# Second-block attentions of a two-block transformer: both heads of a pair per slot, loops written out

**Trace summary.** One profiled execution on the slowest core, in us unless ns is written; L12 is line 12 of the kernel. 1 busy time (PEld: TensorE's weight loads), 2 busy tenths in 40 slices (PEclk: granted clock), 3 DMA queues, 4 the chain that ended last, 5 costly groups with the idle time before them and its releaser, 6 DMA issues.

```text
span 3321.1 us, 64719 instructions
## 1 busy us (share of the span) xinstructions
PE 3191.9 (96%) x26594; PEld 3036.0 (91%) x26594; DVE 1973.3 (59%) x3268; ACT 1589.7 (48%) x2723; POOL 418.8 (13%) x541
## 2 busy tenths in 40 slices
PE   8999999999999999999999999999999999988998
PEld 7889997899999999999999986899999999975898
DVE  5965569645555455665357625584577536765554
ACT  4654456544444444454245535453355424554544
POOL 0000040000000000231001502250013200130000
PEclk9999999999999999999999999999999999998999
DMA  6335482467877776554355521343455435530353
GB/s 246 109 115 183 161 259 90 158 241 287 304 302 293 281 272 242 201 188 150 116 181 182 193 98 32 105 158 114 161 193 188 151 128 192 185 126 0 113 190 105
DMA packets 106059, 580.71 MB, mean 175 GB/s; under 512 B 17105, under 2 KB 29521, under 8 KB 52858
## 3 DMA queue, kind: packets, MB, share of 16 engines
q1 hardware_dynamic: 89376, 489.54, 41.8%
q0 software_dynamic: 13568, 84.91, 6.9%
q10 hardware_dynamic: 2842, 2.34, 0.3%
HBM read 575.08 MB, written 11.04 MB: 176 GB/s over the span
## 4 chain that ended last, share of the span: by engine, by line
PE 82%; DVE 9%; ACT 4%; POOL 2%; issue 1%; DMA 1%; ACTq 0%; SPq 0%; POOLq 0%; DVEq 0%
PE PS L981 73%; DVE CONV L2117 3%; DVE WL L1790 2%; PE PS L1252 2%; PE PS L1022 2%; PE PS L1231 2%; POOL TMP L889 1%; PE PS L1143 1%; PE PS L1241 1%; ACT WH L1366 1%; DMA TMP<-in_w_mod 1%; PE PS L1137 1%; ACT PT L1612 0%; DVE RSTD L1809 0%; DVE NMX L2019 0%
## 5 line engine op out<-in xcount | busy, mean ns | idle before, releaser
L1790 DVE TENSOR_TENSOR WL<-RAW,WH 128x1024 fp32r<-128x1024 f32 (+1 forms) x1018 | 1155.8, 1138 | 890.4 <-ACT WH L1366 884.5
L981 PE MATMUL PS<-UH,WH 128*128 128x256 f32 (+1 forms) x5536 | 1533.7, 283 | 23.8 <-DVE TMP L2177 7.8
L981 PE MATMUL PS<-UL,WH 128*128 128x256 f32 (+1 forms) x5536 | 1519.6, 281 | 0.0
L981 PE MATMUL PS<-UH,WL 128*128 128x256 f32 (+1 forms) x5536 | 1519.5, 281 | 0.0
L1366 ACT ACTIVATE WH<-RAW 128x1024 fp32r<-128x1024 f32 (+1 forms) x1018 | 982.7, 968 | 861.3 <-PE PS L981 837.5
L981 PEld LDWEIGHTS PS<-UH,WH 128*128 128x128 f32 x5536 | 1035.5, 190 | 40.7 <-issue 17.6
L981 PEld LDWEIGHTS PS<-UL,WH 128*128 128x128 f32 x5536 | 1036.3, 190 | 0.7
L981 PEld LDWEIGHTS PS<-UH,WL 128*128 128x128 f32 x5536 | 1033.2, 189 | 0.0
L981 PE MATMUL PS<-HIDH,WH 128*128 128x256 f32 (+1 forms) x2112 | 545.6, 279 | 0.0
L981 PE MATMUL PS<-HIDH,WL 128*128 128x256 f32 (+1 forms) x2112 | 543.9, 278 | 0.0
L981 PE MATMUL PS<-HIDL,WH 128*128 128x256 f32 (+1 forms) x2112 | 543.8, 278 | 0.0
(11 more groups left out here) (210 smaller groups left out, 2434.2 us busy)
## 6 DMA issues: line engine op xcount, KB each, us to landing
RAW<-in_w_gu SPq DMA_DIRECT2D x255, 1024.0 KB, 4.9
RAW<-in_w_dn SPq DMA_DIRECT2D x168, 704.0 KB, 4.1
MRAW<-in_w_mod POOLq DMA_DIRECT2D x36, 1024.0 KB, 6.9
TMP<-in_w_mod POOLq DMA_DIRECT2D x36, 1024.0 KB, 9.7
RAW<-in_w_in SPq DMA_DIRECT2D x30, 1024.0 KB, 8.4
RAW<-in_w_na SPq DMA_DIRECT2D x20, 1024.0 KB, 4.9
RAW<-in_w_o SPq DMA_DIRECT2D x12, 1024.0 KB, 5.0
RAW<-in_w_proj SPq DMA_DIRECT2D x8, 1024.0 KB, 4.9
```

Of the source, the lines that this page charges most:

```text
L981: last = pe.matmul(ps[:, a:b], w, m[:, a:b], start=first and a == 0, stop=final and b == n)
L1790: dve.tensor_tensor(WL[slot][:, 0:hi - lo], RAW[:, p.raw(s), lo:hi], WH[slot][:, 0:hi - lo].bitcast(F32), ALU.subtract).then_inc(s_lo, 1)
```

**Timings so far.**

| what | before |
|---|---|
| time, median of three | 3327.27 us |
| span of the profiled execution | 3321.1 us |
| TensorE busy over the span | 3191.9 us (96%) |
| VectorE, ScalarE busy | 1973.3 us (59%), 1589.7 us (48%) |
| "na": last product before it ends, first product after it begins | about 1973.3, 2117.0 us |
| "wa": the same | about 2959.2, 3082.2 us |
| bias add, 128x256 (VectorE) | 432 ns |
| maximum over 512, over 256 keys (VectorE) | 690, 420 ns |
| inverse, scaling of 128x64 (VectorE) | 153, 284 ns |
| exponential over 512, over 256 keys, and reading its sum (ScalarE) | 680, 470, 200 ns |
| copy of turned weights, 512, 256 (ScalarE) | 600, 380 ns |
| splitting of four output tiles (ScalarE, VectorE) | 597, 692 ns |

**Reference program.**

```python
def second_block(x, c, ctx, ...):
    for i in range(DEPTH):                 # DEPTH = 2
        h_lat = ffn_sublayer(h_lat, ...); h_ctx = ffn_sublayer(h_ctx, ...)
        u_lat, u_ctx = modulate(h_lat, ...), modulate(h_ctx, ...)
        if i % N_MIXERS == 0:              # "na": 16 heads of keys and values; context queries too
            y_lat, y_ctx = neighborhood_attention(u_lat, u_ctx, na_w_qkv[j], na_w_o[j], na_rpb[j], ctx_needed)
        else:                              # "wa": 4 heads of keys and values, rotary turn, sink logit
            y_lat, y_ctx = window_gqa(u_lat, u_ctx, wa_w_qkv[j], wa_w_o[j], wa_sinks[j], ctx_needed)
        h_lat = layer_norm_2(ALPHA_2 * h_lat + m_lat[5] * y_lat, ...)
        h_lat = ffn_sublayer(h_lat, ...)
...
        # latent queries see the window's keys (with bias or mask) and all 256 context keys
        p = jax.nn.softmax(jnp.concatenate([s_win, s_ctx], axis=-1), axis=-1).astype(v.dtype)
        o = (jnp.einsum('bhcqij,bicjhd->bcqhd', p_win, v_r)
             + jnp.einsum('bhcqk,bkhd->bcqhd', p_ctx, vc))
...
    # context queries (first layer alone) see the 256 context keys
    s = jnp.einsum('bqhgd,bkhd->bhgqk', qg, kc).astype(jnp.float32)
```

**Change tried.** Both heads of a pair are worked on in one slot of 128 queries. The two score products take rows 0 to 63 and 64 to 127 of queries and keys as they lie, each into a bank of its own, so the zeroed copies and GpSimd's work on them go. Bias, maximum, sink, sums, inverse and scaling are one VectorE instruction for two heads; exponentials and copies stay one per head. PSUM holds two slots' scores (four banks), one slot of turned weights (two banks) and one of outputs. Loops are written out; the values of "na" from the third pair on are turned between the slots, and so are the last four rotary turns of "wa". The bias of a pair is loaded in one DMA, two pairs ahead, into a buffer used elsewhere for other things, and masked by one GpSimd instruction.

The core of the diff (of the engines' attention functions mostly the new lines):

```diff
-            NB = sb("NB", [P, 2, 2, SEQ], where=region)
-            QS2 = sb("QS2", [P, 2, T2], where=region)
             SB2 = sb("SB2", [P, 4, T2], where=region)
-            PT2 = sb("PT2", [P, 2, T2], where=region)
-            OS2 = sb("OS2", [P, 4, P], where=region)
+            PT2 = sb("PT2", [P, 4, T2], where=region)
+            OS2 = sb("OS2", [P, 2, 4, P], where=region)
 
...
-        PS = [ctx.enter_context(nc.psum_tensor(f"PS{b}", [P, 512], F32)) for b in range(8)]
+        PSA = ctx.enter_context(nc.psum_tensor("PS", [P, 8, 512], F32))
+        PS = [PSA[:, b, :] for b in range(8)]
...
-                a.qs, a.sbf, a.pt, a.os = QS2, SB2, PT2, OS2
                 first_v = 16 if name == "na" else 10
-                a.vsrc = a.vdst = [QKV[:, first_v + v, :] for v in range(values)]
-                if name == "na":
-                    a.keysof = lambda it, grp, c0, n: QKV[:, bass.ds(8 + it, 1), c0:c0 + n].rearrange("p a t -> p (a t)")
-                    a.valuesof = lambda it, grp, nt, col: QKV[0:nt, bass.ds(16 + it, 1), col:col + HD]\
-                        .rearrange("p a t -> p (a t)")
-                else:
-                    a.keysof = lambda it, grp, c0, n: QKV[:, 8 + grp, c0:c0 + n]
-                    a.valuesof = lambda it, grp, nt, col: QKV[0:nt, 10 + grp, col:col + HD]
+                a.vsrc = [QKV[:, first_v + v, :] for v in range(values)]
+                a.chunk = (lambda it: it) if name == "na" else (lambda it: it // 4)
+                a.key0, a.value0 = 8, first_v
+                a.total = nq * groups * inner
...
+        def value_at(a, v):
+
+            return len(a.qts) * (v - 2) + 3
+
+        def out_at(a, it):
+
+            return len(a.qts) * (it + 1) + 1
+
+        def turned_bank(r):
+            return PS[1 + 2 * (r % 2)][:, 0:SEQ] if r < ROPE_EARLY else PS[7][:, SEQ:T2]
+
+        def window_bias_of(it):
+            return TMP[:, 2 * (it % 2):2 * (it % 2) + 2, :]
...
-                    sp.wait_ge(s_pc, ph["naqkv"].p0)
-                    with sp.Fori(0, a.inner) as it:
-                        for half in range(2):
-
-                            sp.wait_ge(s_sb, a.unit0 + it * a.units - a.units + half * len(a.qts) + 2)
-                            sp.dma_start(NB[:, :, half, :], na_bias[it][:, :, :, half, :].rearrange("r q a k -> (r q) a k"))\
-                                .then_inc(s_nbd[half], 16)
+                    sp.wait_ge(s_ul, KC * (U_IDX["naqkv.1"] + 1))
+                    for it in range(a.inner):
+                        if it >= 2:
+                            sp.wait_ge(s_sb, a.unit0 + len(a.qts) * (it - 2) + 2)
+                        sp.dma_start(window_bias_of(it), na_bias[it].rearrange("r q a h k -> (r q) a (h k)"))\
+                            .then_inc(s_nbd[it % 2], 16)
...
-            def stage_queries(a, it, half, src, c0, n):
-
-
-                reach(pool, s_sc, a.unit0 + it * a.units - (0 if half else a.units // 2))
-                r = slice(HD * half, HD * half + HD)
-                pool.tensor_copy(a.qs[r, half, 0:n], src[r, bass.ds(it, 1), c0:c0 + n]
-                                 .rearrange("p a t -> p (a t)")).then_inc(s_stq, 1)
...
+                        pe.wait_ge(s_rope, r - 1 if r < ROPE_EARLY else r)
+                    pe.matmul(turned_bank(r), CST[:, C_PERM:C_PERM + P], QKV[:, ROPE[r], 0:SEQ],
                               start=True, stop=True).then_inc(s_rsw, 1)
...
-                def scores(it, u, grp):
-                    half, qt, k0, nk, _ = unit_of(a, u)
-                    q0, nq = a.qts[qt]
-                    if qt == 0:
-                        pe.wait_ge(s_stq, 2 * (a.it0 + it) + half + 1)
-                    reach(pe, s_ex, freed(a, it, u, 3))
-                    pe.matmul(PS[u % 3][0:nq, 0:nk], a.qs[:, half, q0:q0 + nq], a.keysof(it, grp, k0, nk),
-                              start=True, stop=True).then_inc(s_sc, 1)
...
+                def value(v):
+                    if v < 2:
+                        bank = PS[4 + v]
+                    else:
+                        bank = PS[7]
+                        pe.wait_ge(s_atl, a.it0 + v - 2)
+                    for j, (c, nt) in enumerate(a.vt):
+                        last = pe.transpose(bank[:, j * P:(j + 1) * P], a.vsrc[v][:, c:c + nt], IDENT)
+                    last.then_inc(s_vt, 1)
+
+                def scores(g):
+                    it, qt = divmod(g, n)
+                    k0, nk, _ = seen_by(a, qt)
+                    if g >= 2:
+                        pe.wait_ge(s_ex, a.unit0 + g - 1)
+                    if name == "wa" and qt == 0 and it >= 4:
+                        pe.wait_ge(s_rope, ROPE_EARLY + it - 3)
+                    for half in range(2):
+                        r = slice(HD * half, HD * half + HD)
+                        last = pe.matmul(PS[2 * (g % 2) + half][:, 0:nk], QKV[r, it, qt * P:(qt + 1) * P],
+                                         QKV[r, a.key0 + a.chunk(it), k0:k0 + nk], start=True, stop=True)
+                    last.then_inc(s_sc, 1)
+
+                def turn(g):
+                    k0, nk, tiles = seen_by(a, g % n)
+                    pe.wait_ge(s_ex, a.unit0 + g + 1)
+                    if g:
+                        pe.wait_ge(s_pt, a.unit0 + g)
+                    else:
+                        pe.wait_ge(s_vs, a.kv0 + 2)
+                    for half in range(2):
+                        for x, j in enumerate(tiles):
+                            c = a.vt[j][0] - k0
+                            last = pe.transpose(PS[4 + half][:, x * P:(x + 1) * P], SB2[:, 2 * (g % 2) + half, c:c + P], IDENT)
                     last.then_inc(s_tp, 1)
 
+                def times_values(g):
+                    it, qt = divmod(g, n)
+                    _, _, tiles = seen_by(a, qt)
+                    pe.wait_ge(s_pt, a.unit0 + g + 1)
+                    pe.wait_ge(s_vs, a.kv0 + a.chunk(it) + 1)
+                    if g:
+                        pe.wait_ge(s_o, a.unit0 + g)
+                    for half in range(2):
+                        out = PS[6][:, HD * half:HD * half + HD]
+                        for x, j in enumerate(tiles):
+                            last = pe.matmul(out, PT2[:, 2 * (g % 2) + half, x * P:(x + 1) * P],
+                                             QKV[:, a.value0 + a.chunk(it), j * P + HD * half:j * P + HD * half + HD],
+                                             start=(x == 0), stop=(x == len(tiles) - 1))
                     last.then_inc(s_pv, 1)
 
+                def out_turned(it):
+                    pe.wait_ge(s_o, a.unit0 + n * (it + 1))
+                    pe.wait_ge(s_atl, a.it0 + it)
+                    pe.wait_ge(s_vs, a.kv0 + min(it + 3, a.values))
+                    if name == "wa":
+                        pe.wait_ge(s_rope, len(ROPE))
+                    for qt in range(n):
+                        last = pe.transpose(PS[7][:, qt * P:(qt + 1) * P], OS2[:, it % 2, qt, :], IDENT)
                     last.then_inc(s_ot, 1)
 
+                scores(0)
+                value(0)
+                value(1)
+                scores(1)
+                for g in range(a.total + 2):
+                    if g + 2 < a.total:
+                        scores(g + 2)
+                    if g < a.total:
+                        turn(g)
+                    if 1 <= g <= a.total:
+                        times_values(g - 1)
+                    if name == "wa" and ROPE_EARLY + g < len(ROPE):
+                        turned_pairs(ROPE_EARLY + g, ROPE_EARLY + g + 1)
+                    for v in range(2, a.values):
+                        if g == value_at(a, v):
+                            value(v)
+                    for it in range(a.total // n):
+                        if g == out_at(a, it):
+                            out_turned(it)
...
+                def exps(g):
+                    it, qt = divmod(g, n)
+                    _, nk, _ = seen_by(a, qt)
+                    act.wait_ge(s_sb, a.unit0 + g + 1)
+                    for half in range(2):
+                        b = 2 * (g % 2) + half
+                        last = act.activation(SB2[:, b, 0:nk], PS[b][:, 0:nk], ACT.Exp, bias=NM[:, b:b + 1],
+                                              accum_out=DEN[:, b:b + 1])
                     if a.sink:
+                        b = 2 * (g % 2)
+                        last = act.activation(ESK[:, b:b + 2], ESK[:, b:b + 2], ACT.Exp)
                     last.then_inc(s_ex, 1)
 
+                def copy_turned(g):
+                    _, nk, _ = seen_by(a, g % n)
+                    act.wait_ge(s_tp, a.unit0 + g + 1)
+                    if g >= 2:
+                        act.wait_ge(s_pv, a.unit0 + g - 1)
+                    for half in range(2):
+                        last = act.activation(PT2[:, 2 * (g % 2) + half, 0:nk], PS[4 + half][:, 0:nk], ACT.Copy)
+                    last.then_inc(s_pt, 1)
+
+                def value(v):
```

(238 more changed lines are left out.)

22 lines of the change are left out of this document (removed).

**Predicted.** TensorE's work per pair was taken to bound the attentions, with waits on exponentials in the second. Terms of -3 us (first attention), -14 (second's pairs) and -10 (drain, start) summed to about -27: forecast 3300 us, range 3276 to 3322.

**After the run.** New time over old: 0.9861, so faster.

The kernel takes 3280.25 us (median of four, 3270.63 to 3284.45) against 3325.91 us (median of four, 3317.80 to 3342.93): a ratio of 0.9861 with a 95% interval of 0.9826 to 0.9895, 45.7 us less. In the two profiled executions the span falls by 52.2 us (3321.1 to 3268.9). Almost all of that lies in the attentions, measured on the chain from the end of the last product ahead to the start of the first product behind: "na" 143.7 to 128.4 us, "wa" 123.8 to 87.3 us, together 51.8 us. The rest of the span is 3053.6 and 3053.2 us.

What follows compares the result with a forecast made beforehand.

Steps and rivals of the forecast that it cites:

- TensorE's work per pair bounds the first attention: First attention: TensorE is the busy engine, 37.40 of 40 us, so its work per head pair counts.
- the score products overlap: Both attentions: second head's first pass overlaps first head's second, so 1.3 us per two heads instead of 1.7.
- shallower buffers put a softmax on the chain: Both attentions: slot end releases scaling, bias, maximum, exponentials, 4.4 us or 5.0 with sink; one slot of TensorE work covers it.
- the forecast for a pair of the second attention: Second attention: two slots plus the round-out wait, about 10.5 us against 12.3, giving 8 x 1.8 = -14 us.
- the slot, forecast at 4.3 us: TensorE work of a joint 512-key slot: about 4.3 us, against 4.7 before.
- the softmax, forecast at 5.0: Second attention, with the sink: scaling, then bias and maximum of the slot after next, then two exponentials, 5.0 us.
- its softmax without the sink: First attention: scaling, bias and maximum (0.3 + 2.0 us), then two exponentials (1.8), given as about 4.4 us.
- a pair of the first attention would come to 16 us with no gain: First attention: a pair comes to about 16 us with shallower buffering, against 15.7 before, so no gain.
- the first attention's start saves some 6 us: First attention: values moved into the loop save some 6 us at the start, against small losses, net -3 us.
- the removed break and the start give 10 us in the second attention: Second attention: no drain between its groups (25 us to the next out-turn, not 12.3), and the start: -10 us more.
- The way to a slower kernel: Row halves run serially, every chain wait shows: first attention 17.5 us a pair, about 3332 us; slower by over 0.5%: 0.07.

**Why the prediction was right in kind and short in size.**

A pair here is two heads, a slot the work of both heads for 128 queries, and the chain is the sequence of work that sets the end. The median fell by 45.7 us; in the two profiled executions the span fell by 52.2, and 51.8 of these lie in the two attentions. The main cause is a shorter step from one head pair to the next, above all in the second attention: 8.50 us instead of 12.29, over the seven steps 26.5 us. In the first attention it is 14.69 instead of 15.70, 7.1 us. Two parts lie outside the pairs. The second attention no longer stops between two groups: from the first pair's last product with the values to its end it takes 61.3 us instead of 98.7, which is 10.9 more than the seven steps give. The first attention's first pair is done 23.3 us after the start of the stage instead of 30.6, 7.3 us, with two values turned ahead of the first scores where there were eight. The start of the second attention (1.0 us longer) and the end of the first (0.9 shorter) nearly cancel.

Within the pairs, the largest part that an experiment isolated is the overlap of the two score products in the two row halves. Four passes over 512 keys take 1.06 us of the chain for two heads, against 2 x 0.86 before. With both products put on the same 64 rows they take 1.91 us, and the pairs grow from 14.69 and 8.50 us to 16.16 and 9.55 at full clock, 20.2 us over 16 pairs. Part of this is that passes over 64 rows one after the other are slower than those of before; scaled by 0.66 of the 0.85 us, about 16 us of the gain over the kernel before come from it, an estimate. With every VectorE instruction of the attentions made per head again, the pairs grew by 0.69 and 0.45 us, 9.1 us. Against the 8 x 1.01 + 8 x 3.79 = 38.4 us by which 16 pairs got shorter, some 13 us stay open: longer runs of products with the values (16 passes in 1.75 us against twice 1.05) and the new order of the waits were not tested alone. The break was tested: with the second attention split into two groups again, that stage grew by 11.0 us (87.3 to 98.3).

Three rivals fall away. Loops written out in the kernel before left the time at 1.0011 of it. With the output turned back at once, as before, the new kernel took 3273.36 us, no longer than with the later turning. And TensorE waited for GpSimd's zeroed copies only twice in the whole kernel before, 4.8 us together, so they did not set its pairs.

Point by point:

- That TensorE's work per pair bounds the first attention, and that the score products overlap: right in the main; TensorE is busy for 35.26 of 40 us there, 37.40 before. The forecast of 1.3 us for two heads was too long; 1.06 was measured. The Trainium skill's page TensorEngine Tiling (Array Packing), section Theoretical Speedup, gives up to 2 times for a contraction of at most 64; here it is 1.91 over 1.06, 1.8 times.
- That shallower buffers put a softmax on the chain: right. But the forecast for a pair of the second attention was two slots and a wait for the rounding of the output, 10.5 us; measured are one slot and then one softmax, 3.90 + 4.60 = 8.50 us, with the other slot beside the softmax. The steps mis-sized are the slot, forecast at 4.3 us with the values as twice 1.05 (measured: scores 1.13, turning 1.02, values 1.75), the softmax, forecast at 5.0, and the output's split, which costs 0.33 us on the chain. So a pair got 3.79 us shorter, not 1.8. The steps that the forecast lists for its softmax without the sink add up to 4.1 us, not the 4.4 that it gives.
- That a pair of the first attention would come to 16 us with no gain: wrong, by the terms of the slot. It takes 14.69 us; its two 512-key slots on the chain have scores of 1.06 us for 1.3 and values of 1.73 for 2.1, together 1.2 of the 1.3 us. The forecast's softmax there, 4.4 us, measures 4.0 to the end of the exponentials, but 1.6 us for copies that ScalarE makes behind it follow on the chain, and the forecast left those out: 5.6 us in all.
- That the first attention's start saves some 6 us: right, 7.3.
- That the removed break and the start give 10 us in the second attention: right for the sum, 10.9 and -1.0, and all of it is the break.
- The way to a slower kernel, row halves that run one after the other with every wait showing, was laid out with 17.5 us a pair and 3332 us. With the first half of that condition made real the pair was 16.16 us at full clock, but the kernel took 3394.04 us (3342.18 to 3454.74), with TensorE at half clock for 60 us of the first attention: the forecast did not have the clock in it.

The sum was -27 us for 51.8 measured in the attentions of the traces and 45.7 in the time, and the two pair times hold the difference: 8 x 1.3 us in the first attention and 8 x 2.0 in the second. The time lies only 4 us above the low end of the range, 3276 us, for the same reason.

**What to carry to other kernels.**

Where a product contracts over 64, give two independent products the two row halves and banks of their own before thinking of finer schedules: two heads' scores then cost 1.06 us here instead of 1.72, without zeroed copies. When a pipeline gets fewer and larger slots, ask which of its work runs beside the wait: here two slots cost one slot plus one softmax, 8.50 us, and not two slots and a wait, 10.5. Take the size of a run of products from a trace as a run where there is one, not as a multiple of short ones. A break between groups is priced by the first slots that run with nothing beside them, here 11.0 us, where only 6.3 us pass from the last output turned to the next scores. And moving work to a later place is not free: the output turned one slot later made a pair of the first attention 0.43 us longer.

**What the runs showed of the hardware.**

With both score products of a slot on rows 0 to 63, TensorE ran at half its clock (0.50 of full, so 1.2 GHz of 2.4) for three stretches of 20 us in the first attention, though it is shown busy without a gap; before the fall it had waited 1.17 us and 1.59 us for ScalarE. Busy time by engine in that kernel (columns as in the first fence):

```profile
1980.00:2000.00 20.00, 20.00 (x64) 14.39 (x64) 3.92 (x9) 5.80 (x18) 2.35 (x1) 0.50 0.09 27
2000.00:2020.00 20.00, 20.00 (x73) 15.52 (x72) 4.11 (x10) 8.39 (x24) 2.34 (x1) 0.50 0.08 27
2020.00:2040.00 20.00, 20.00 (x66) 14.37 (x65) 5.94 (x12) 5.87 (x16) 1.81 (x1) 0.50 0.08 26
2040.00:2060.00 20.00, 19.14 (x112) 14.64 (x110) 6.91 (x15) 10.21 (x31) 0.72 (x2) 0.89 0.08 27
```

The same instructions on both row halves had a clock of 0.91 from 1960 to 1980 and 1.00 from 1980 to 2060 in the kernel after. The Trainium skill's page TensorE: Matmul & The Clock Gate, Part 1 on the HAM clock gate, says that "the default state is throttled, and activity releases the throttle". In this trace 60 us of shown activity did not release it. Rows 0 to 63 alone are no bar to full clock either: from 2060 to 2100 us the same kernel ran the same instructions at 1.00, busy for 19.14 us of each 20. Why it stayed slow for the 60 us was not tested. The four executions of this kernel took 3342 to 3455 us, which is why only its pairs at full clock are used above.

Stages that no experiment touched took 3053 to 3082 us together in the eight traces, a spread as large as most effects looked for here.
